# Four output chunks by stream before each norm of the second block, and two units that take the latents first

**Trace summary.** The page is one execution under the profiler, slowest core; times in us unless marked ns, Lnnn a source line. Parts: engine busy times, 40 slices in busy tenths (PEclk is TensorE's granted clock), DMA queues, the critical chain, the costliest instruction groups (busy, mean ns, idle before and its releaser), DMA issues.

```text
span 3047.7 us, 44078 instructions
## 1 busy us (share of the span) xinstructions
PE 2888.9 (95%) x18932; PEld 2613.2 (86%) x18932; DVE 1773.0 (58%) x2512; ACT 1121.0 (37%) x1471; POOL 0.2 (0%) x4
## 2 busy tenths in 40 slices
PE   8997998998999899799999988999998999989898
PEld 8997998998999799788888867888887888865898
DVE  6657666765455577665456454654556555563554
ACT  4434444444444444332223343321223212253443
POOL 0000000000000000000000000000000000000000
PEclk9999999999999899899999999999999999998999
DMA  7663565666544266453443401344344344231452
GB/s 252 219 196 125 166 201 173 206 216 211 163 138 130 83 209 200 144 164 113 152 132 118 111 28 56 125 132 158 114 149 138 111 152 142 84 114 34 153 181 97
DMA packets 410168, 440.94 MB, mean 145 GB/s; under 512 B 20402, under 2 KB 371574, under 8 KB 409846
## 3 DMA queue, kind: packets, MB, share of 16 engines
q1 hardware_dynamic: 409830, 437.67, 44.9%
q10 hardware_dynamic: 144, 0.46, 0.0%
HBM read 433.11 MB, written 4.98 MB: 144 GB/s over the span
## 4 chain that ended last, share of the span: by engine, by line
PE 87%; DVE 7%; ACT 4%; issue 2%; DMA 0%; DVEq 0%; ACTq 0%; SPq 0%
PE bank L264 86%; ACT hi L864 1%; DVE lo L1419 1%; PE bank L275 1%; DVE in_lo L1525 1%; DVE x L1575 0%; ACT tmp L908 0%; ACT in_hi L898 0%; DVE tmp L1514 0%; DVE tmp L1553 0%; DVE tmp L1714 0%; DVE stat L1499 0%; DVE stat L1501 0%; ACT stat L886 0%; ACT stat L888 0%
## 5 line engine op out<-in xcount | busy, mean ns | idle before, releaser
L264 PE MATMUL bank<-in_hi,hi 128*128 128x256 f32 (+1 forms) x3688 | 1184.4, 321 | 70.5 <-DVE in_lo L1525 36.9
L264 PE MATMUL bank<-in_lo,hi 128*128 128x256 f32 (+1 forms) x3688 | 1175.0, 319 | 0.0
L264 PE MATMUL bank<-in_hi,lo 128*128 128x256 f32 (+1 forms) x3688 | 1174.8, 319 | 0.0
L1419 DVE TENSOR_TENSOR lo<-raw,hi 128x2048 fp32r<-128x2048 f32 (+5 forms) x360 | 768.2, 2139 | 492.5 <-ACT hi L864 492.1
L864 ACT ACTIVATE hi<-raw 128x2048 fp32r<-128x2048 f32 (+5 forms) x360 | 643.0, 1789 | 674.1 <-PE bank L264 674.0
L264 PEld LDWEIGHTS bank<-in_hi,hi 128*128 128x128 f32 x3688 | 713.1, 193 | 127.5 <-issue 37.6
L264 PEld LDWEIGHTS bank<-in_hi,lo 128*128 128x128 f32 x3688 | 713.4, 193 | 45.1
L264 PEld LDWEIGHTS bank<-in_lo,hi 128*128 128x128 f32 x3688 | 713.8, 194 | 44.1
L264 PE MATMUL bank<-h_hi,hi 128*128 128x256 f32 (+1 forms) x1548 | 493.0, 318 | 13.0 <-DVE h_lo L1790 6.3
L264 PE MATMUL bank<-h_hi,lo 128*128 128x256 f32 (+1 forms) x1548 | 490.0, 317 | 0.0
L264 PE MATMUL bank<-h_lo,hi 128*128 128x256 f32 (+1 forms) x1548 | 489.9, 316 | 0.0
(11 more groups left out here) (152 smaller groups left out, 1866.2 us busy)
## 6 DMA issues: line engine op xcount, KB each, us to landing
raw<-in_ffn_w_gate SPq DMA_DIRECT2D x88, 1024.0 KB, 5.4
raw<-in_ffn_w_up SPq DMA_DIRECT2D x88, 1024.0 KB, 5.4
raw<-in_ada_w SPq DMA_DIRECT2D x72, 1024.0 KB, 5.2
raw<-in_ffn_w_down SPq DMA_DIRECT2D x61, 1024.0 KB, 5.2
raw<-in_attn_w_qkv SPq DMA_DIRECT2D x36, 1024.0 KB, 5.0
raw<-in_ffn_w_down SPq DMA_DIRECT2D x20, 768.0 KB, 4.8
raw<-in_ab_w_in SPq DMA_DIRECT2D x8, 1024.0 KB, 5.6
raw<-in_ffn_w_down SPq DMA_DIRECT2D x12, 512.0 KB, 3.9
```

What stands on the lines that cost most here:

```text
L264: done = self.q.e.matmul(out, lhs, rhs, start=start, stop=stop)
L1419: self.q.e.tensor_tensor(lo[:, 0:n], raw[:, 0:n], hi[:, 0:n].bitcast(F32), ALU.subtract).then_inc(*self.mark("lo_split", ("lo", j)))
```

**Starting point.**

| what | value |
|---|---|
| median of 3 runs | 3047.51 us (3046.64 to 3050.39) |
| the profiled execution's own time | 3049.58 us |
| its span, first to last instruction | 3047.7 us |
| TensorE busy | 2888.9 us (95%) |
| VectorE busy | 1773.0 us (58%) |
| ScalarE busy | 1121.0 us (37%) |
| TensorE on the chain that ended last | 87% |
| mean granted TensorE clock | 0.975 of full speed |

**Computes.**

```python
def rmsnorm(x, g):
    y = x * lax.rsqrt(jnp.mean(x * x, axis=-1, keepdims=True) + EPS)
    return y * g

def half_ffn(x, shift, scale, gate, g, w_gate, w_up, w_down):
    h = rmsnorm(x, g) * (1 + scale) + shift
    return x + 0.5 * gate * ((jax.nn.silu(h @ w_gate) * (h @ w_up)) @ w_down)

# second block, for layer 0 and 1; x_l: latents, x_c: context
x_l, x_c = half_ffn(x_l, ...), half_ffn(x_c, ...)
h_l, h_c = (rmsnorm(x, norm_g[layer, 1]) * (1 + mod[4]) + mod[3] for x in (x_l, x_c))
# layer 0: Fourier and neighbourhood attention; layer 1: latent attention (q of the latents alone)
y_l, y_c = mixer(h_l, h_c, ...)
x_l = half_ffn(x_l + mod[5] * y_l, ...)
x_c = half_ffn(x_c + mod[5] * y_c, ...)      # layer 0 alone
```

**Change tried.** In each of the four places the last four output chunks, not two, are made by stream. The latents' four come first. The weights of the four in the feed-forwards lie in three units: the first 8 rows of tiles of two columns, the last two rows of all four columns, and the first 8 rows of the other two columns. The mean of the latents is asked for after the first part of the context's. In the next stage the first two units (gate and up, the two units of the Fourier branch, or one unit of the latent attention behind its two query units) take the latents first, unit by unit, and then the context, unit by unit; before, only the first unit was cut so. VectorE and ScalarE make the norm in two parts, `norm_tail` before the stage's end and `norm_start` after it, with the splits of the next units between its steps at other places. The latent attention's kept latents move to another buffer, and ScalarE keeps and squares them before the context's normed chunks. Each feed-forward's third pair of output chunks loses its `tick`, so the modulation's work comes later by those.

```diff
@@ -295,40 +295,43 @@
             return hi[:, c, t0:t0 + n], lo[:, c, t0:t0 + n]
         return chunk
 
-    def project(self, tag, w_dram, n_out, x, n, backwards=False, order=None, epoch=None):
-
+    def project(self, tag, w_dram, n_out, x, n, backwards=False, order=None):
 
         view = w_dram.rearrange("(k p) n -> p k n", p=P)
         width = min(2 * P, n_out)
         for c0 in sorted(range(0, n_out, width), reverse=backwards):
             unit, hi, lo = self.take(view[:, :, c0:c0 + width])
             keys = [(*tag, c0 // P + i) for i in range((width + P - 1) // P)]
-            if self.norming and n == 2 * S:
-                self.start_product(unit, hi, lo, epoch, keys)
-            else:
-                self.product(unit, hi, lo, hi.shape[1], x, n, keys, order)
+            self.product(unit, hi, lo, hi.shape[1], x, n, keys, order)
 
     def product(self, unit, hi, lo, n_k, x, n, keys, order=None):
         banks = [self.bank(*key) for key in keys]
         events = [[("full", key)] for key in keys]
         events[-1].append(("used", unit))
         self.accumulate(hi, lo, [b[:, 0:n] for b in banks], n_k, x, events, order,
-                        self.advance if self.norming else None)
-
-    def start_product(self, unit, hi, lo, epoch, keys):
-        banks = [self.bank(*key) for key in keys]
-        self.accumulate(hi, lo, [b[:, 0:S] for b in banks], DC, self.inputs(epoch, 0, S), [(), ()],
-                        midway=self.advance)
-        events = [[("full", keys[0])], [("full", keys[1]), ("used", unit)]]
-        self.accumulate(hi, lo, [b[:, S:2 * S] for b in banks], DC, self.inputs(epoch, S, S), events)
-
-    def advance(self):
-
-        name, step = self.norming
-        if step in (0, 2):
-            s = step // 2
-            self.mean(name, s, self.m["tmp"][:, s * S:s * S + S])
-        self.norming = (name, step + 1) if step < 2 else None
+                        self.second_mean if self.norming else None)
+
+    def start_products(self, takes, epoch):
+
+
+        units, all_banks = [], []
+        for src, keys in takes:
+            units.append(self.take(src))
+            all_banks.append([self.bank(*key) for key in keys])
+            self.accumulate(*units[-1][1:], [b[:, 0:S] for b in all_banks[-1]], DC, self.inputs(epoch, 0, S),
+                            [() for _ in keys], midway=self.second_mean if self.norming else None)
+        for (_, keys), (unit, hi, lo), banks in zip(takes, units, all_banks):
+            events = [[("full", key)] for key in keys]
+            events[-1].append(("used", unit))
+            self.accumulate(hi, lo, [b[:, S:2 * S] for b in banks], DC, self.inputs(epoch, S, S), events)
+
+    def first_mean(self, name):
+        self.mean(name, 0, self.m["tmp"][:, 0:S])
+        self.norming = name
+
+    def second_mean(self):
+        self.mean(self.norming, 1, self.m["tmp"][:, S:2 * S])
+        self.norming = None
 
     def mean(self, name, s, total):
@@ -394,20 +397,21 @@
                 elif i == 4 and f0 == 0:
                     self.first_products(gate, up)
                     names = []
+                elif self.norming:
+                    self.start_products([(w[:, :, 0:2 * P], [(name, i, 0), (name, i, 1)])
+                                         for name, w in (("gate", gate), ("up", up))], epoch)
+                    names = []
                 for name in names:
                     w = gate if name == "gate" else up
                     keys = [(name, i, f0), (name, i, f0 + 1)]
                     unit, hi, lo = self.take(w[:, :, f0 * P:f0 * P + 2 * P])
-                    if self.norming:
-                        self.start_product(unit, hi, lo, epoch, keys)
-                    else:
-                        self.product(unit, hi, lo, DC, x, n, keys)
-                        self.tick()
+                    self.product(unit, hi, lo, DC, x, n, keys)
@@ -434,25 +438,32 @@
 
     def down_by_stream(self, i, g, first, last, down, both_norm):
 
-        h_hi, h_lo = self.k.h_views(2 * S)
-        parts = [(first, last - 7), (last - 7, last)]
-        units = [self.take(down[:, f0:f1, (DC - 2) * P:]) for f0, f1 in parts]
+        h = self.k.h_views(2 * S)
+        mid, d0 = first + 8, DC - 4
+        units = [self.take(down[:, first:mid, d0 * P:(d0 + 2) * P]), self.take(down[:, mid:last, d0 * P:]),
+                 self.take(down[:, first:mid, (d0 + 2) * P:])]
         for s in BOTH:
-            keys = [("down", i, g, DC - 2, s), ("down", i, g, DC - 1, s)]
+            keys = [("down", i, g, d, s) for d in range(d0, DC)]
             banks = [self.bank(*key) for key in keys]
-            for (f0, f1), (unit, hi, lo) in zip(parts, units):
-                for d in range(2):
-                    events = ([("full", keys[d])] if f1 == last else []) + \
-                        ([("used", unit)] if s and d else [])
+
+            def part(which, f0, f1, cols, opens, closes, final):
+                unit, hi, lo = units[which]
+                for col, d in cols:
+                    events = ([("full", keys[d])] if closes else []) + ([("used", unit)] if s and final == d else [])
                     for f in range(f0, f1):
                         self.mm3(banks[d][:, 0:S],
-                                 (hi[:, f - f0, d * P:d * P + P], lo[:, f - f0, d * P:d * P + P]),
-                                 [h[:, f - first, s * S:s * S + S] for h in (h_hi, h_lo)],
-                                 f == first, f == last - 1, *(events if f == f1 - 1 and events else ()))
-                if s == 1 and f0 == first:
-                    self.norming = (both_norm, 0)
-                    self.advance()
-        self.advance()
+                                 (hi[:, f - f0, col * P:col * P + P], lo[:, f - f0, col * P:col * P + P]),
+                                 [v[:, f - first, s * S:s * S + S] for v in h],
+                                 opens and f == f0, closes and f == f1 - 1,
+                                 *(events if f == f1 - 1 and events else ()))
+
+            part(0, first, mid, [(0, 0)], True, False, None)
+            if s == 1:
+                self.first_mean(both_norm)
+            part(0, first, mid, [(1, 1)], True, False, 1)
+            part(1, mid, last, [(0, 0), (1, 1)], False, True, None)
+            part(1, mid, last, [(2, 2), (3, 3)], True, False, 3)
+            part(2, first, mid, [(0, 2), (1, 3)], False, True, 3)
 
     def first_products(self, gate, up):
...
@@ -714,21 +725,15 @@
     def project_gated(self, epoch, w_dram, norm):
 
         view = w_dram.rearrange("(k p) n -> p k n", p=P)
-        x, x0, x1 = (self.inputs(epoch, t0, n) for t0, n in ((0, 2 * S), (0, S), (S, S)))
-        self.project(("na_out",), w_dram[:, 0:D - 2 * P], D - 2 * P, x, 2 * S)
-        unit, hi, lo = self.take(view[:, :, D - 2 * P:])
-
-        def begin():
-            self.norming = (norm, 0)
-            self.advance()
-
+        self.project(("na_out",), w_dram[:, 0:D - 4 * P], D - 4 * P, self.inputs(epoch, 0, 2 * S), 2 * S)
+        units = [self.take(view[:, :, d * P:(d + 2) * P]) for d in (DC - 4, DC - 2)]
         for s in BOTH:
-            keys = [("na_out", DC - 2, s), ("na_out", DC - 1, s)]
-            banks = [self.bank(*key) for key in keys]
-            events = [[("full", keys[0])], [("full", keys[1])] + ([("used", unit)] if s else [])]
-            self.accumulate(hi, lo, [b[:, 0:S] for b in banks], DC, (x0, x1)[s], events,
-                            midway=begin if s else None)
-        self.advance()
+            for (unit, hi, lo), d in zip(units, (DC - 4, DC - 2)):
+                keys = [("na_out", d, s), ("na_out", d + 1, s)]
+                banks = [self.bank(*key) for key in keys]
+                events = [[("full", keys[0])], [("full", keys[1])] + ([("used", unit)] if s else [])]
+                self.accumulate(hi, lo, [b[:, 0:S] for b in banks], DC, self.inputs(epoch, s * S, S), events,
+                                midway=(lambda: self.first_mean(norm)) if s and d == DC - 4 else None)
 
     def latent_sum(self, name, first, n_chunks, n):
         ps = self.bank("sum", name)
@@ -744,7 +749,8 @@
         xq, xk = self.inputs(epoch, 0, S), self.inputs(epoch, 0, n)
         self.project(("mla_q",), w_in[:, 0:256], 256, xq, S)
         self.project(("mla_q2",), w_in[:, 256:384], 128, xq, S)
-        self.project(("mla_kv",), w_in[:, 384:512], 128, xk, n)
+        view = w_in.rearrange("(k p) n -> p k n", p=P)
+        self.start_products([(view[:, :, 384:512], [("mla_kv", 0)])], epoch)
         self.latent_sum("q", 7680, 3, S)
         self.project(("mla_kr",), w_in[:, 512:576], 64, xk, n)
         self.latent_sum("kv", 7680 + 3 * S, 1, n)
@@ -865,19 +871,36 @@
                 self.split += 1
             self.place += 1
 
-    def advance(self):
-        name, layer, i, shift, step = self.norming
-        if step == 0:
-            self.root(name, 0, 0)
```

(213 more changed lines are left out.)

**Estimate beforehand.** TensorE, idle while VectorE and ScalarE make normed chunks, sets the end at the second block's four norms. Gains 8 + 4 + 2 = 14 us, less 5 us given back: 3047.5 - 9 = 3038.5 us, range 3024 to 3050.

**After the run.** Run time went up by 1.3%.

| | before | after |
|---|---|---|
| median | 3047.35 us | 3088.24 us |
| ratio to before, 95% interval | 1 | 1.0133 (1.0119 to 1.0147) |
| span of the profiled execution | 3047.7 us | 3086.1 us |
| TensorE busy | 2888.9 us (x18932) | 2897.3 us (x19328) |
| mean granted clock | 0.975 | 0.970 |

One of the changed kernel's four executions took 6074.54 us at a mean granted clock of 0.477 and is left out of the ratio; the other three took 3087.95 to 3088.50 us.

What follows compares the result with a forecast made beforehand.

Steps and rivals of the forecast that it cites:

- The waits for the means' sums (4.3 us) and for splits (2.6 us) mostly go: Between first and last of the second block's four norms, TensorE's waits for sums and lo splits mostly vanish: 4 + 2 us gained.
- The waits for normed chunks fall by 8 us: At the second block's four norms, TensorE's 28.1 us of waits for in_lo chunks shrink by 8 us; the chain stays serial.
- 5 us given back for narrower products, a later split and the clock: Estimated 5 us loss: products cut from 512 to 256 columns, later split, slow clock at the second unit behind the norms.
- Nothing lost in the latent attention: At the latent attention, 0 us given back, since its kept latents now go ahead of the context's chunks.
- The other side: Moved split makes 2.29 us waits at four norms, in_lo waits stay: 3049 us; no own chance, within 0.2% had 0.31.

**Why the prediction was wrong.**

It forecast 9 us gained, 3038.5 us; the kernel lost 40.9 us. **The main cause is where TensorE asks for the weights of a feed-forward's tail** (its last four output chunks, now made by stream). The new tail takes three weight units, and its code asks for all three before the first product; the kernel before took two. There are three split slots, so the third unit's slot is the one of the last unit ahead of the tail, free only when that unit's products end; its split (1.89 us on ScalarE, then 2.29 us on VectorE) also stands behind the residual work of the two chunks before. TensorE waited 7.91, 6.89 and 7.91 us at the three feed-forward tails and slow products followed. With each unit asked for at its first use, and nothing else changed, the kernel took 3050.28 us instead of 3088.24 us.

The clock is the second part. Without the gaps the stretches of the three tails, each with the norm's chunks behind it, shrank by 12.7, 12.2 and 11.6 us, where the waits were 7.91, 6.89 and 7.91 us, and TensorE was busy 13.9 us less for the same products: about 4 to 5 us of each stretch were slow products. In the 8 us after the first gap the clock was 0.73 and 50 products started; without the gap it was 1.00 and 70 started, a loss of about 2 us. The rest was lost further on, at the normed chunks, where in 8 us the clock was 0.57 on average and 36 products started; without the gap the same work ran at 1.00 and 61 started. Why the low clock fell on those products was not tested. The Trainium skill (TensorE: Matmul & The Clock Gate, Part 1: The HAM clock gate) says that the array's clock is throttled by default and released by recent activity, between 1.2 and 2.4 GHz; the trace agrees at the tails, with products 0.21 us apart behind the first gap and 70 of them in 8 us without it. It does not agree at the start of the latent attention, where the clock stayed at the lower level for 16.9 us in which TensorE was busy throughout (last section); there the measurement decides.

Step by step, as the prediction put it:

- *The waits for the means' sums (4.3 us) and for splits (2.6 us) mostly go.* Half right: the first went to 0. The second is the step that failed: it rose to 34.1 us. The prediction says where the split of the next unit is moved to, and nothing of where TensorE requests the tail's units. With the slips repaired (below) the wait for splits is 2.6 us again, so even then that term gave nothing.
- *The waits for normed chunks fall by 8 us.* Mis-sized: from 28.1 to 24.8 us, and to 25.8 us in the kernel with all repairs (late requests, an earlier split of the key-value unit, and the modulation's dropped ticks, pieces of work that VectorE does between the splits, put back). The code does not shorten the chain of residual add, square, sum, mean, root, scale and subtract; the longer tail lets three latent chunks be made before it ends. That this is why the 8 us did not come is argued and not tested.
- *5 us given back for narrower products, a later split and the clock.* About right for the narrower products, of which there are 396 more: with all repairs TensorE is busy 5.3 us longer than before. But the slow products that followed the three gaps took 13.9 us.
- *Nothing lost in the latent attention.* Wrong in the trace: its key-value unit was split behind the eight context chunks, a wait of 9.47 us. It cost the time nothing that could be measured: with the split made early the kernel took 3087.54 us instead of 3088.24, and with the late requests in as well 3050.73 instead of 3050.28. In the traces the 8 us saved were mostly given back, since the attention's first 20 us then ran at a clock of 0.57 instead of 1.00.
- *The other side: a new split wait of 2.29 us at each norm, 3049 us.* The right kind of wait, named as the lesser chance, but for the unit behind a norm and not for the tail's own. It was three times as long (6.89 to 7.91 us), since it held both halves of the split and the residual work in front, and the slow products came on top.

With those three repairs the kernel takes 3050.58 us, 1.0017 of before (1.0007 to 1.0026). So the idea of the change, without its slips, gains nothing here and rather costs 0.1 to 0.3%: the waits at the four norms (chunks, sums and splits) fall from 35.0 to 28.4 us, but TensorE is busy 2894.2 us instead of 2888.9 us with the narrower products.

**What to carry to other kernels.**

When a stage holds several buffered units at once, look at where the consumer asks for each, not only at where the producer makes it: a request for all of them in front of the first use turns a pool of three slots into no lead at all. Follow the slot back to its last reader and the producer's queue up to that point, and add the slow products behind the gap to its price. A wait that is taken away counts only in the run's time: here 8 us went in one stretch and came back in the next.

**What the runs showed of the hardware that was not expected.**

The first 20 us of the latent attention's products ran at a granted clock of 0.57 (34 products) in the kernel before and at 0.57 (35) in the three kernels whose key-value unit did not wait, but at 1.00 (74 and 72) in the two with the wait of 9.47 us ahead of it, although TensorE was busy over 19 of the 20 us in all of them and the 13 to 14 us in front ran at 1.00 everywhere. The wait right in front of the first product is 2.75 us long in all six, so it alone does not decide. In the kernel before (that wait, the 1.3 us behind it, the low stretch, and what follows):

```profile
2740.20:2742.80 2.60, 0.00 (x0) 0.00 (x0) 1.82 (x1) 2.60 (x5) 0.00 (x0) 1.00 0.78 211
2742.90:2744.20 1.30, 1.30 (x3) 0.54 (x4) 0.37 (x1) 0.00 (x0) 0.00 (x0) 1.00 0.98 342
2744.30:2761.20 16.90, 16.90 (x31) 6.49 (x30) 3.45 (x9) 4.08 (x10) 0.00 (x0) 0.50 0.20 64
2761.40:2780.00 18.60, 18.60 (x84) 9.69 (x82) 6.59 (x21) 6.32 (x15) 0.00 (x0) 1.00 0.00 0
```

So the clock fell from the upper of its two levels (2.4 GHz) to the lower (1.2 GHz) a little over 1 us after a short wait had ended, and stayed there for 16.9 us while the engine was busy throughout. An idle stretch some 55 us earlier went with its not falling. What links them was not tested and stays open; there is one trace of each kernel.
